# A hybrid decoder step on one core: squares taken first, the index projection begun between the transposes, query rows loaded one block earlier, probability transposes reordered

### What does this kernel compute?

```python
def mixer_layer(x, pos, attn_fn, conv_prev, h0, g_pre, w_in, ...):
    h = rmsnorm(x, g_pre)                               # 1024 prompt rows + 8 x 4 sample rows, width 1024
    q, k, v, ga, qi, ki, wi, z, xbc, dt = split_proj(h @ w_in)
    qi = apply_rope(qi.reshape(B, T, 8, 64), cos, sin)  # indexer queries and keys
    ki = apply_rope(ki, cos, sin)
    att = attn_fn(q, k, v, qi, wi, ki) * silu(ga)       # top 256 keys by index score, relative bias, softmax
    xbc_c, conv_state = causal_conv(xbc, conv_prev, conv_w, conv_b)
    y, h_final = ssd_scan(...)                          # Mamba-2 head group
    ssm = rmsnorm((y + d_skip * xs) * silu(z), g_ssm)
    return x + rmsnorm(concat([att, ssm]) @ w_out, g_post), k, v, ki, h_final, conv_state
# sample rows attend to keys and values gathered from paged caches (cache_k, cache_v) by the chosen slots
```

### Which lines change?

The first block is rearranged. ACT takes the squares of tiles 4 to 8 in a row, without copies of transposes between them; DVE copies halves of two tiles instead of four, and ACT does the others. PE transposes tiles 0 to 4, projects tile 0, transposes tiles 5 to 8 and goes on with tile 1. The last columns of `Wq` are loaded right behind the others. The five matmuls of the bias tables, and DVE's copies of them, move from before the projection to between it and the index scores. The broadcast rows of sample queries 0 and 1 are loaded in the first block, under the z projection, not at the start of the second. In the attention PE transposes the first unit of step p-1 ahead of the values of step p-2, and ACT's order becomes: copy of that unit, both exponentials, copy of the second unit.

```diff
@@ sync, first block
                         sp.dma_start(Wq[:, :, 0:NIDX - H], w_v[:, :, C_QI:C_QI + NIDX - H]).then_inc(s_w[0], 16)
+                        sp.dma_start(Wq[:, :, NIDX - H:NIDX], w_v[:, :, C_DT:C_DT + H]).then_inc(s_wsm, 16)
...
-                sp.dma_start(Wq[:, :, NIDX - H:NIDX], w_v[:, :, C_DT:C_DT + H]).then_inc(s_wsm, 16)
                 sp.dma_start(W[:, 1], w_v[:, :, 0:512]).then_inc(s_w[1], 16)
...
                             sp.dma_start(o["conv_sample"][0, b], stailT[TD * b + 1:TD * b + TD, :]).then_inc(s_tails_stored, 16)
+                        for q in range(2):
+                            sp.dma_start(qbc[q], proj[0, SEQ + q:SEQ + q + 1, :].to_broadcast([P, AW])).then_inc(s_first_q, 16)
@@ tensor, first block
-                for t in range(NT + 1):
-                    m, pair = rows(t), 2 * (t % 4)
+                def x_transposes(t):
+                    m, pair = rows(t), 2 * t if t < 4 else 4 + 2 * (t % 2)
                     pe.wait_ge(s_xn, t + 1)
                     if t >= 4:
-                        pe.wait_ge(s_hA, t - 3)
-                        pe.wait_ge(s_hB, min(4, t - 3))
-                    if t == NT:
-                        pe.wait_ge(s_hC, 1)
+                        pe.wait_ge(s_hA, t - 1)
+                        pe.wait_ge(s_hC, t - 3)
                     for k in range(KT):
                         ins = pe.transpose(ps[:, pair + k // 4, (k % 4) * m:(k % 4 + 1) * m],
                                            xt[0:m, t, k * P:(k + 1) * P], ident[0:m, 0:m])
                     ins.then_inc(s_xT, 1)
-                pe.wait_ge(s_hA, NT + 1)
-                pe.wait_ge(s_hC, NT - 3)
-                pe.wait_ge(s_const, 16 * 16)
-                pe.matmul(ps[0:H, 6, 0:384], relb[:, :], hots[:, 0:384], start=True, stop=True)
-                for t in range(TD):
-                    ins = pe.matmul(ps[:, 7, H * t:H * t + H], hots[:, 384 + P * t:512 + P * t], relb[:, :], start=True, stop=True)
-                ins.then_inc(s_bias_sums, 1)
+
+                for t in range(5):
+                    x_transposes(t)
+                pe.wait_ge(s_hB, 2)
                 pe.wait_ge(s_w[0], 16)
                 pe.wait_ge(s_wsm, 16)
...
                     ins.then_inc(s_idx_proj, 1)
+                    if t == 0:
+                        for n in range(5, NT + 1):
+                            x_transposes(n)
+                        pe.wait_ge(s_hA, NT + 1)
+                        pe.wait_ge(s_hC, NT - 1)
                     if t:
                         idx_transposes(t - 1)
...
                 pe.wait_ge(s_idx_T_out, 2 * NT + 3)
+                pe.wait_ge(s_const, 16 * 16)
+                pe.matmul(ps[0:H, 6, 0:384], relb[:, :], hots[:, 0:384], start=True, stop=True)
+                for t in range(TD):
+                    ins = pe.matmul(ps[:, 7, H * t:H * t + H], hots[:, 384 + P * t:512 + P * t], relb[:, :], start=True, stop=True)
+                ins.then_inc(s_bias_sums, 1)
...
                 pe.wait_ge(s_w[1], 16)
+                pe.wait_ge(s_bias_tables, 2)
                 for u in range(0, NU, 2):
@@ scalar, first block
                 for t in range(4, NT + 1):
                     square(t)
-                    if t < NT:
-                        hT_half(t - 4, 0, s_hA)
+                hT_half(0, 0, s_hA)
+                hT_half(1, 0, s_hA)
                 act.wait_ge(s_ms, 4)
                 nc.scalar.activation(rstd[:, 4:NT + 1], rec[:, 4:NT + 1], ACT.Sqrt).then_inc(s_sqrt, 1)
-                for t in range(4, NT + 1):
+                for t in range(2, NT + 1):
                     hT_half(t, 0, s_hA)
                     hT_half(t, 1, s_hC)
@@ vector, first block
                 for t in range(4):
                     normalise(t)
-                    if t:
-                        dve.wait_ge(s_xT, t)
-                        V.tensor_copy(hT[:, 4:8, (t - 1) * P:t * P], ps[:, 2 * t - 1, :].rearrange("p (k r) -> p k r", k=4)).then_inc(s_hB, 1)
-                dve.wait_ge(s_xT, 4)
-                V.tensor_copy(hT[:, 4:8, 3 * P:4 * P], ps[:, 7, :].rearrange("p (k r) -> p k r", k=4)).then_inc(s_hB, 1)
+                for t in range(2):
+                    dve.wait_ge(s_xT, t + 1)
+                    V.tensor_copy(hT[:, 4:8, t * P:(t + 1) * P], ps[:, 2 * t + 1, :].rearrange("p (k r) -> p k r", k=4)).then_inc(s_hB, 1)
                 row_scales(1, 4, NT + 1)
...
-                dve.wait_ge(s_bias_sums, 1)
-                V.tensor_copy(gnear[:, :], ps[0:H, 6, 0:384]).then_inc(s_bias_tables, 1)
-                V.tensor_copy(pbias[:, :], ps[:, 7, 0:TD * H]).then_inc(s_bias_tables, 1)
-
...
+                dve.wait_ge(s_bias_sums, 1)
+                V.tensor_copy(gnear[:, :], ps[0:H, 6, 0:384]).then_inc(s_bias_tables, 1)
+                V.tensor_copy(pbias[:, :], ps[:, 7, 0:TD * H]).then_inc(s_bias_tables, 1)
                 for u, (n, h) in enumerate(UNITS):
@@ sync, second block
-                sp.dma_start(qbc[0], proj[0, SEQ:SEQ + 1, :].to_broadcast([P, AW])).then_inc(s_q_row[0], 16)
...
                 for q in range(1, NS):
                     if q >= 2:
                         sp.wait_ge(s_G_used, 2 * (q - 1))
-                    sp.dma_start(qbc[q % 2], proj[0, SEQ + q:SEQ + q + 1, :].to_broadcast([P, AW])).then_inc(s_q_row[q % 2], 16)
+                        sp.dma_start(qbc[q % 2], proj[0, SEQ + q:SEQ + q + 1, :].to_broadcast([P, AW])).then_inc(s_q_row[q % 2], 16)
@@ tensor, second block
+                    if 1 <= p <= NP:
+                        att_T(2 * p - 2)
                     if p >= 2:
                         att_pv(p - 2)
                     if 1 <= p <= NP:
-                        att_T(2 * p - 2)
                         att_T(2 * p - 1)
@@ scalar, second block
                 for p in range(NP + 1):
-                    for e in range(2):
-                        u = 2 * p + e
-                        if p < NP:
-                            soft(u)
-                        if p and not dve_evacuates(u - 2):
-                            prob_evac(act, nc.scalar.copy, s_probs_out_act, u - 2)
+                    if p:
+                        prob_evac(act, nc.scalar.copy, s_probs_out_act, 2 * p - 2)
+                    if p < NP:
+                        soft(2 * p)
+                        soft(2 * p + 1)
+                    if p:
+                        prob_evac(act, nc.scalar.copy, s_probs_out_act, 2 * p - 1)
```

More of the change, by code:

```diff
@@ L411, in build @@
         s_q_nat = sem("s_q_nat")
+        s_first_q = sem("s_first_q")
         s_gates_T = sem("s_gates_T")
@@ L617, in _ @@
                 sp.wait_ge(s_q_nat, 32)
+                sp.wait_ge(s_first_q, 32)
             @block.gpsimd
@@ L680, in idx_transposes @@
                     pe.wait_ge(s_rope, 5 * (t + 1))
-                    if t == 0:
-                        pe.wait_ge(s_bias_tables, 2)
                     if t >= 2:
@@ L980, in hT_half @@
                     nc.scalar.copy(hT[:, 4 * a:4 * a + 4, t * P:t * P + m],
-                                   ps[:, 2 * (t % 4) + a, 0:4 * m].rearrange("p (k r) -> p k r", k=4)).then_inc(done, 1)
+                                   ps[:, (2 * t if t < 4 else 4 + 2 * (t % 2)) + a, 0:4 * m].rearrange("p (k r) -> p k r", k=4)).then_inc(done, 1)
                 for t in range(4):
@@ L2161, in key_logits @@
                 def key_logits(q):
-                    dve.wait_ge(s_q_row[q % 2], 16 * (q // 2 + 1))
+                    if q >= 2:
+                        dve.wait_ge(s_q_row[q % 2], 16 * (q // 2))
                     if q:
```

### Where does the old version spend its time?

The page is one execution under the profiler, slowest core; times in us unless marked ns, Lnnn a source line. Parts: engine busy times, 40 slices in busy tenths (PEclk is TensorE's granted clock), DMA queues, the critical chain, the costliest instruction groups (busy, mean ns, idle before and its releaser), DMA issues. The chain is left out here.

```text
span 1150.0 us, 13462 instructions
## 1 busy us (share of the span) xinstructions
PE 1013.4 (88%) x4687; PEld 538.2 (47%) x4687; DVE 774.1 (67%) x1552; ACT 486.4 (42%) x856; POOL 264.9 (23%) x271
## 2 busy tenths in 40 slices
PE   2998988899999998999999946768887998799997
PEld 2776333344444444444445534445564552544442
DVE  4312477568988998989994549998978683732222
ACT  5212364338787876035546335655552220300000
POOL 0001000000000000015333268865541876000000
PEclk9899999999999998999999958898999999789999
DMA  8200302403131312042011478644449766512210
GB/s 286 78 5 18 142 10 85 158 10 113 38 113 41 109 47 94 1 158 110 36 41 59 97 267 233 176 141 130 126 113 324 211 208 202 207 53 74 79 47 30
DMA packets 67224, 128.46 MB, mean 112 GB/s; under 512 B 10372, under 2 KB 28220, under 8 KB 66644
## 3 DMA queue, kind: packets, MB, share of 16 engines
q1 hardware_dynamic: 55636, 85.31, 22.1%
q0 software_dynamic: 11520, 42.29, 12.3%
HBM read 103.23 MB, written 24.35 MB: 111 GB/s over the span
## 5 line engine op out<-in xcount | busy, mean ns | idle before, releaser
L825 PE MATMUL ps<-WA,hT 128*128 128x512 f32 x448 | 193.3, 593 | 0.3 <-ACTq L1069 0.3
L1340 DVE TENSOR_SCALAR_CACHE_REDUCE R<-scores,bracket 128x512 f16<-128x512 f32 (+4 forms) x160 | 151.9, 1009 | 1.1
L825 PEld LDWEIGHTS ps<-WA,hT 128*128 128x128 f32 x448 | 84.8, 190 | 106.2 <-issue 106.2
L639 POOL TENSOR_TENSOR WK<-WK,pt 128x512 f16<-128x512 f16 x32 | 48.1, 1517 | 355.8 <-DVE WK L1384 355.8
L1084 ACT ACTIVATE XB<-XB,bracket 32x4100 f16<-32x4100 f32 x32 | 118.7, 3709 | 13.4 <-DVE bracket L1335 13.4
L876 PE MATMUL ps<-hT,WA 128*128 128x512 f32 x256 | 115.2, 606 | 0.0
L876 PEld LDWEIGHTS ps<-hT,WA 128*128 128x128 f32 x256 | 48.5, 194 | 58.8 <-issue 58.6
L1697 POOL DMA_INDIRECT hT<-in_cache_v,row_index x64 | 67.8, 1059 | 29.7 <-issue 14.5
L1697 POOL DMA_INDIRECT hT<-in_cache_k,row_index x64 | 68.0, 1063 | 10.6 <-issue 9.0
L704 PE MATMUL ps<-WA,hT 128*128 128x296 f32 x256 | 66.7, 421 | 0.0
L2365 DVE TENSOR_SCALAR rope_sb<-rope_sb 128x1 f32<-128x1 f32 (+2 forms) x11 | 1.7, 153 | 96.2 <-ACT R L2131 94.8
(11 more groups left out here) (390 smaller groups left out, 1765.9 us busy)
## 6 DMA issues: line engine op xcount, KB each, us to landing
WA<-in_w_in SPq DMA_DIRECT2D x7, 2048.0 KB, 8.4
XB<-in_x_prompt SPq DMA_DIRECT2D x16, 512.0 KB, 6.9
QIT<-out_proj SPq DMA_DIRECT2D x32, 256.0 KB, 4.0
out_proj<-QIT SPq DMA_DIRECT2D x28, 256.0 KB, 2.0
XB<-out_proj SPq DMA_DIRECT2D x6, 1024.0 KB, 9.7
xbc_t<-R SPq DMA_DIRECT2D x8, 528.0 KB, 2.9
out_y_prompt<-R SPq DMA_DIRECT2D x8, 512.0 KB, 2.9
XB<-xbc_t SPq DMA_DIRECT2D x1, 2560.0 KB, 12.5
```

Of the source, the lines that this page charges most:

```text
L639: nc.gpsimd.tensor_tensor(OBV[par][:, 1, :, :].rearrange("p c (b t) -> p c b t", t=TD), OB[par].rearrange("p c (b t) -> p c b t", t=TD), p ...
L825: ins = pe.matmul(ps[0:m, n % 3, :], hT[:, k, t * P:t * P + m], W[:, buf, k, :], start=(k == 0), stop=(k == KT - 1))
L1340: V.tensor_scalar(junk[:, offs[n]:offs[n] + L], SC[:, offs[n]:offs[n] + L], mid[:, k:k + 1], None, ALU.is_ge, ALU.add, accum_out=cnt[:, k: ...
```

### How fast was the old version?

| | |
|---|---|
| median of 3 runs | 1145.26 us (1144.72 to 1146.21) |
| profiled execution, own time | 1151.84 us |
| its span in the trace | 1150.0 us |
| PE busy | 1013.4 us (88%) |
| DVE busy | 774.1 us (67%) |
| ACT busy | 486.4 us (42%) |
| POOL busy | 264.9 us (23%) |

### Did it help?

Change in run time: -0.96%.

The changed kernel takes 1135.86 us (median of 10 runs, 1132.31 to 1141.85) against 1146.41 us before (10 runs, 1144.72 to 1155.95). The ratio is 0.9904 with a 95% interval of 0.9883 to 0.9925, that is 11.0 us less (8.6 to 13.4). The forecast was 1136.3 us, counted as 9 us less than 1145.26 us, the median of the first three runs; over all ten runs before, the median is 1.15 us higher.

What follows compares the result with a forecast made beforehand. In each of three stages one engine's ordered list sets the pace. Gains of 2.5 (head), 6 (start of attention) and 3 us (steps) sum to 11.5, cut to 9 for later waits: 1136.3 us, range 1129 to 1144.

Steps and rivals of the forecast that it cites:

- The head: First block on PE: tile 1 begins 5.5 us sooner, about 3 us lost at the index scores; net gain 2.5 us.
- tile 0's duration: PE's projection of tile 0 in the first block, taken as 9.9 us (36.76 to 46.73).
- What the head gave back: Start of index scores: moved bias sums, copies and the table's store make ACT's first relu come 3 us later.
- The query rows: Start of the attention: DVE's idle waits of 8.8 and 2.8 us for rows; 6 of the 11.6 us counted as gain.
- the second wait: Start of the attention: DVE's idle 2.8 us for the row of query 1, its load counted as gone.
- The steps: Attention steps: the new order hides PE's waits for ACT, 0.15 us over 20 steps, 3 us gained.
- The absorption of 2.5 us: Whole kernel: later waits absorb some of the 11.5 us sum, so 9 us was forecast.
- The strongest way to the other side: Attention: ACT's second copy holds PE up 0.5 us in 32 steps (16 us), gathers keep its start: 1151 us; slower 0.09.

Runs made afterwards that it cites:

- bias early, new head: Rearranged first block alone, but the five bias matmuls right behind the transposes between tiles 0 and 1, against the kernel before: 1144.29 us against 1147.82, ratio 0.9968.
- head, transposes not between: Rearranged first block alone, but transposes of tiles 5 to 8 ahead of tile 0's projection, against the kernel before: 1140.39 us, ratio 0.9957.

### Why was the prediction right, and where its terms were off?

The forecast was 9 us less, as a sum of three gains (head 2.5, query rows 6, attention steps 3) with 2.5 us taken off for absorption. Measured were 11.0 us less (8.6 to 13.4). Each part was also run alone: the new first block gave 3.9 us (0.9 to 6.9), the early query rows 3.7 us (0.2 to 7.1), the new order of the steps 5.5 us (2.3 to 8.7). The three add up to 13.1 us, 2.1 us more than the whole, which lies within the scatter. So the main cause of the outcome is not one wait but three, in three stages: PE idle in the head (the ninth tile's projection came 8.5 us sooner), DVE idle for a broadcast row at the start of the attention (4.45 us sooner), and PE idle behind ACT's exponentials and copies in the attention steps (29.9 us of waits in the trace before, and 24.4 us or more in every kernel with the old order; 14.1 us after). Each gave a part of its gain back in another wait.

**The head: right in kind, too small.** The forecast had PE begin tile 0's projection near 26 us and tile 1's near 41 us, with the transposes of the last tiles between them; they began at 25.03 and 37.96. Of the 3.0 us at tile 1, about 1 us is the earlier start. The mis-sized term is tile 0's duration. It was taken as 9.9 us, from the trace before, and took 8.1 us. In that trace the stretch had a mean granted clock of 0.83:

```profile
36.70:46.70 10.00, 10.00 (x35) 7.43 (x35) 1.51 (x10) 0.00 (x0) 0.00 (x0) 0.83 0.01 1
```

and in the changed kernel 1.00:

```profile
25.00:33.10 8.10, 8.10 (x35) 6.16 (x34) 4.92 (x16) 1.07 (x2) 0.00 (x0) 1.00 0.74 240
```

The step of the prediction that failed is thus that a duration read at a lowered clock stays with the instruction when it is moved. The granted clock is full speed (2.4 GHz) or half of it (1.2 GHz), and a mean of 0.83 is a mixture. Before, PE came to tile 0 from an idle time of 1.15 us and 1.7 us of small bias matmuls; now it comes from eight full transposes behind an idle time of 2.05 us. That this made the difference is not shown: another run of the same old first block had a full clock there and 8.2 us.

**What the head gave back: 3 us forecast, 3.7 us measured.** The ninth tile is 8.5 us earlier, the first relu 4.8 us. Where the 3.7 us lie was said rightly: bias matmuls, copies, store of the table. In the trace the matmuls took 3.3 us there (1.43 and 1.87) and not the 1.9 us that they had taken in the head. With only the first block changed and the bias matmuls put back between tiles 0 and 1, the ninth tile fell back by 5.4 us, and the first relu came at 113.89 us instead of 112.79: the late place was no loss. With all transposes ahead of tile 0's projection the ninth tile came only 1.1 us later, so the interleaving is the small part of the head; the squares taken in a row (DVE's second scaling 3.8 us sooner), the bias matmuls moved out (1.7 us) and the clock (1.7 us) are the large ones. The last is no merit that is sure to come back: against the run of the old first block with a full clock (ninth tile at 105.39 us, first relu at 116.46 us) the head is 7.6 us ahead at the ninth tile and 3.6 us at the first relu. In the runs, the new first block alone gave 3.9 us, for the 2.5 us forecast.

**The query rows: 6 us forecast, 3.7 to 4.5 us measured.** The first product of a query came 4.45 us sooner within the second block, both in the whole change and with the rows alone. Of DVE's wait of 8.8 us for the row of query 0, 4.3 us remained for the gathered keys; that the keys would end part of the wait had been said. Mis-sized was the second wait, 2.8 us for query 1, which the forecast counted as gone. It moved to query 2 (2.84 us), since only two buffers exist and the third row can't be loaded before query 0 is done.

**The steps: 3 us forecast, 5.5 us (2.3 to 8.7) measured alone.** The forecast took 0.15 us of PE's waiting from each of 20 late steps. That was too small: with the new orders alone, PE's waits for ACT in the attention came to 12.0 us, where kernels with the old order have 24.4 to 29.9 us, while its waits for DVE came to 27.1 us and not 19.1 to 22.2 us. The attention is eight blocks, one for each tile of 128 rows, and the traces show where the gain can be read. Lengths of a block in us, from one of DVE's products with the gate to the next (the first from the first load):

| kernel | 1st block | 2nd | 8th |
|---|---|---|---|
| old order, old row loads (four traces) | 33.97 to 34.15 | 16.9 to 17.2 | 23.3 to 23.6 |
| query rows early, old order | 29.7 | 17.0 | 23.3 |
| PE's new order alone | 34.8 | 18.2 | 21.7 |
| both new orders, old row loads | 34.8 | 18.1 | 20.3 |
| whole change | 30.0 | 18.6 | 20.3 |

The new order costs 1.7 to 1.9 us in the first two blocks, which the forecast left out, and gains 3 us in the last. (In the second block that is not the clock: both new orders took 18.1 us at a mean granted clock of 0.79, and one of the old ones 17.2 us at 0.74.) In the five between, the same code differs by up to 7.8 us from trace to trace, so how the rest of the 5.5 us is spread stays open. PE's order alone brought nothing that can be measured (1.002 of before, 0.9985 to 1.0055); ACT's order alone was not run.

**The absorption of 2.5 us was not found behind the attention.** From the first load of the sample states to the end of the kernel, the trace before has 283.0 us and the one after 282.6 us. What was gained ahead of it is still there at the end. The sum of the forecast before this term, 11.5 us, lies nearer to the 11.0 us measured than the forecast of 9 us.

**Luck in the number.** The forecast time missed by 0.4 us, but the forecast gain by 2.0 us (9 for 11.0). The time came out so near because it was counted from a median of 3 runs that lay 1.15 us under that of all ten, and because in the sum the query rows were about 2 us too large while the head and the steps were too small.

**The strongest way to the other side** was that ACT's copy of the second unit, now behind both exponentials, would hold PE up by 0.5 us in each of 32 steps (16 us), for a time of 1151 us. (By its own terms, with only the 2.5 us of the head on the other side, it would be 1158.8 us.) This wait did come, but in few places. Where PE goes from one attention block to the next, it transposes the gate into the bank that this copy must empty first. PE's waits there, from the waits view of 690 to 850 us (sum, count, longest, in us), first before and then after:

```profile
PE ps L1777 <- ACT hT L509: 2.7, 4, 0.9
```

```profile
PE ps L1781 <- ACT hT L510: 11.2, 4, 4.1
```

The longest of them after, with ACT's two exponentials and its copy (the whole change):

```profile
764.55 0.94 ACT L2042 ACTIVATE R<-R,nmx 128x768 f32<-128x768 f32 x1 [2.88 <-DVE nmx L2253]
...
765.48 0.92 ACT L2042 ACTIVATE R<-R,nmx 128x768 f32<-128x768 f32 x1
...
766.40 0.72 ACT L510 COPY hT<-ps 128x512 f32<-128x512 f32 x2
...
767.01 0.66 PE L1781 MATMUL ps<-ident_sb,XB 128*128 128x128 f32 x4 [4.15 <-ACT hT L510]
```

Inside the blocks the copy is hardly waited for (0.69 us in one late step). So the new order trades many small waits in the steps for one of 3 to 4 us at each of three block ends, and PE's waits for ACT together still fell from 29.9 to 14.1 us. A gate transposed at another place, or ACT's copy ahead of the second exponential in those steps alone, was not tried.

### What carries over to other kernels?

Look for waits that an order of issue makes, and not the data: a weight that landed 13 us before its first use, a row loaded behind 2 MB whose first use came later, a copy queued behind an exponential. When two engines pass work to each other in steps, look at both orders together: here PE's alone was worth nothing that could be measured. Then look for the new waits as well, at the first steps and at the block ends, where a new order that is right for the steady part may cost something. Before a duration is carried to a new place, read the granted clock of the stretch it comes from.

### What did the runs show of the hardware?

**The clock of the same instructions differs from run to run.** Four kernels have the same old first block on PE, to the instruction. For tile 0's projection they show a granted clock of 0.83 (above), 0.76, 0.74 and 1.00. The second is the kernel with the early query rows, the third (not printed) the one with the new order of the steps, the fourth the one with PE's order alone:

```profile
38.30:49.10 10.80, 10.80 (x34) 7.92 (x34) 1.51 (x10) 0.00 (x0) 0.00 (x0) 0.76 0.01 1
```

```profile
37.60:45.80 8.20, 8.20 (x34) 6.31 (x34) 1.51 (x10) 0.00 (x0) 0.00 (x0) 1.00 0.01 2
```

It took 10.8 us in one and 8.2 us in the other. The Trainium skill, "TensorE: Matmul & The Clock Gate", Part 1, says that the number of slow matmuls with which one and the same kernel starts varies from run to run. These traces show the like 37 us into the kernel: 8.2 to 10.9 us for the same 32 matmuls.

**The same holds for the attention, where it is worth more.** With both engines in the old order and the old loads, from the first load of the second block to the first load of the sample states:

| kernel | granted clock, 690 to 850 us | length of the attention, us |
|---|---|---|
| before | 0.88 | 204.5 |
| bias early, new head | 0.90 | 200.7 |
| head, transposes not between | 0.93 | 196.3 |
| new head alone | 0.94 | 196.2 |

The first and the last of these, from the windows view:

```profile
690.00:850.00 160.00, 125.19 (x1050) 81.52 (x1052) 144.45 (x273) 89.60 (x210) 111.86 (x124) 0.88 0.55 156
```

```profile
690.00:850.00 160.00, 126.63 (x1151) 85.30 (x1150) 145.72 (x276) 93.02 (x209) 110.52 (x121) 0.94 0.56 160
```

The same instructions took up to 8.3 us longer where the mean granted clock was lower. That goes together; that the clock is the cause, and not a fruit of the same waits, was not tested. The changed kernel's profile had 0.87 and 196.9 us, so against the trace before, at nearly the same clock, its attention is 7.6 us shorter. Compared with the trace of the new head alone (0.94) it would seem 0.7 us longer, and the early rows alone (0.92) and the new orders alone (0.90) had 193.7 and 193.0 us, both less than the whole change. A gain of 3 us in this stage can't be read from two single traces, only from stretches with a full clock in both or from many runs.
